# How far ahead the weights of the second stage are rounded and subtracted: counted in split tiles instead of in all tiles

## The chip, the cores and the metric

The kernel runs as one program on the 8 cores of one Trainium2 chip. Every core runs the same instructions on its own share of the tokens (64 of the 512 prompt frames and one of the 8 sample streams), and reads all weights. The metric is the device time of the slowest core, in microseconds (us). A core has a matrix engine (PE, TensorE), a vector engine (DVE, VectorE), an activation engine (ACT, ScalarE), a general engine (POOL, GpSimd) and an engine that here only issues transfers (SP, SyncE). Each works through a queue of its own in order; they meet only at semaphores.

## The reference, cut to what matters

The reference is one layer of a streaming encoder. The second stage computes the mixer inputs and the two attentions. Its weights are 32-bit floats, and its products have to be more exact than one pass of rounded operands.

```python
xm = rmsnorm(x) * (1 + sc1) + sh1
h  = xm @ w_in              # queries, keys and values of both attentions, forget gate, two channel gates
fq, fk, fv, ff, bq, bk, bv, ga, gb = split(h)
ya = forgetting_attention(fq, fk, fv, ff)     # 8 heads x 128
yb = band_attention(bq, bk, bv)               # 8 heads x 128
merged = sigmoid(ga) * (ya @ w_branch_fox) + sigmoid(gb) * (yb @ w_branch_band)
# adaLN rows (c @ w_ada), an output projection and the PEER experts follow
```

## The kernel before

**Stages.** A first stage makes the normalised, modulated input `xm`, as two rounded parts `xm_hi` and `xm_lo`. A second stage makes queries, keys, values, gates and the attentions. A third stage has the branch and output products and the choice of experts, and the last stage gathers expert rows and sums them.

**One stream of weight tiles.** All weights of the first three stages come as tiles of 128x1024 floats (512 KB), in one fixed order, the list `plan`. SP loads them in that order (`WeightStream.load`) into a ring of `RAW` = 8 buffers, `weight_raw`. Tile n can be loaded once tile n-8 has left its buffer.

**Whole and split tiles.** A tile is "whole" or "split". PE multiplies a whole tile as it lies (`next_whole`); its buffer is free when PE has used it. The adaLN tiles and the cached keys and values are whole. A split tile is first cut in two parts, so that three products give the wanted exactness. ACT rounds it into `weight_hi` (`round`, L157), and then DVE or POOL subtracts that from the raw tile into `weight_lo` (`subtract`, L168); the raw buffer is free after the subtraction. There are `SPLIT` = 3 buffers for each part, so ACT can round split tile j only when PE has used split tile j-3. Key and value tiles are subtracted on POOL, query and gate tiles on DVE.

**The order of the second stage.** `second_schedule` writes out a list of steps, and PE, ACT and DVE each walk this list and do their share of each step. POOL only subtracts, in one run over the whole stage. There are 8 pairs of heads p, and for each, four steps `kv` (p, m) of two split tiles (96 matmuls, L433). Behind each `kv` come some tiles of other kinds, chosen by p:

- p = 0 and 1: five adaLN tiles (L214).
- p = 2 and 3: five adaLN tiles, then two gate tiles (split, L406 to L408).
- p = 4, and (5, 0): two gate tiles only. Behind (5, 0) come also the eight whole tiles of cached keys (`s_scores`).
- (5, 1) to (7, 0): three adaLN tiles, then two gate tiles. Behind (5, 3) come also the eight whole tiles of cached values (`s_values`).
- (7, 1) to (7, 3): two gate tiles only, then the rest of the gates, with the attention of the last pair and of the sample between them.

After the gate tiles of a step comes a piece of attention for the pair before: `scores`, `turn_v`, `turn`, `values`. Turns of adaLN rows (`ada_turn`) and stores (`kv_store`, `gate_store`, `ada_store`, issued by ACT) stand right behind the `kv` step.

**Who does what in a step.** ACT and DVE first run the splitting ahead, up to a bound reckoned from `at`, the position in the plan behind the tiles of this step, and then do the step's own work. For `kv`, DVE's own work is to copy the result out of PSUM (L876 to L878). PE has two PSUM slots in turn for such results, so it can't take the slot after next before DVE has read the first. For `scores`, DVE takes the maximum, ACT the exponential (L780), and DVE scales (L819, L821). The gates add up in a bank of their own, which DVE copies to `gate_staged` (L869) after eight tiles; PE waits for that before the next gate.

The bound before is `at + 3` for ACT and `at + 2` for DVE, counted in tiles of both kinds.

Of the kernel before, what the change touches and what calls it, by code (L numbers as in the profile page):

```python
# [51 lines left out]
RAW, SPLIT = 8, 3  # L52
# [5 lines left out]
class Chip:  # L58


    def __init__(self, nc, ctx):
        self.nc, self.ctx = nc, ctx
        self.psum = ctx.enter_context(nc.psum_tensor("psum", [P, 8 * WIDE], F32))

        self.out_ready = self.sem("out_ready")
        self.out_read = self.sem("out_read")
        self.filled = 0
        self.emptied = 0
        self.products = 0
        self.full_at = []  # L70
# [34 lines left out]
class WeightStream:  # L105
# [4 lines left out]
    def __init__(self, c, plan):  # L110
        self.c, self.plan = c, plan
        self.raw = c.sb("weight_raw", [P, RAW, TILE])
        self.hi = [c.sb(f"weight_hi{s}", [P, TILE], F32R) for s in range(SPLIT)]
        self.lo = [c.sb(f"weight_lo{s}", [P, TILE], F32R) for s in range(SPLIT)]
        self.loaded = [c.sem(f"weight_loaded{s}") for s in range(RAW)]
        self.rounded = c.sem("weight_rounded")
        self.divided = {who: c.sem(f"weight_divided_{who}") for who in ("pool", "dve")}
        self.split_used, self.whole_used = c.sem("weight_split_used"), c.sem("weight_whole_used")
        self.count = []
        self.cut = []  # L120
        seen = {"whole": 0, "split": 0, "pool": 0, "dve": 0}
        for kind, _ in plan:
            both = "whole" if kind == "whole" else "split"
            self.count.append(seen[both])
            self.cut.append(seen[kind])
            seen[both] += 1
            if kind != "whole":
                seen[kind] += 1
        self.issued = self.cut_hi = self.at = 0
        self.cut_lo = {"pool": 0, "dve": 0}  # L130

    def load(self, sp, until):

        while self.issued < min(until, len(self.plan)):
            n = self.issued
            if n >= RAW:
                before = n - RAW
                kind = self.plan[before][0]
                if kind == "whole":
                    sp.wait_ge(self.whole_used, self.count[before] + 1)  # L140
                else:
                    sp.wait_ge(self.divided[kind], self.cut[before] + 1)
            sp.dma_start(self.raw[:, n % RAW], self.plan[n][1]).then_inc(self.loaded[n % RAW], 16)
            self.issued += 1
# [359 lines left out]
def tiles_of_step(step):  # L504

    return {"forget": 2, "query": WIDE_TILES, "kv": 2, "ada": 1, "gate": 1}.get(
        step[0], (8, 4)[step[1]] if step[0] in ("s_scores", "s_values") else 0)


def second_stage(c, inp, ws, ada, k, xm_hi, xm_lo, y_t, gate_rows, proj, logf_out):  # L510
# [4 lines left out]
    with ExitStack() as tmp:  # L515
# [42 lines left out]
        with nc.Block() as block:  # L558
            @block.sync
            def _(sp):  # L560
                ws.load(sp, ws.mix_from + RAW)
# [190 lines left out]
            @block.scalar  # L752
            def _(act):
                act.dma_start(past_rows[:, 0:PAST], inp["cache_logf"]).then_inc(past_in, 16)

                act.dma_start(kv[:, 1, :, 0:TP], inp["cum_mask"]).then_inc(cum_in, 16)
                for b in range(2):
                    act.dma_start(bias[:, b, :], inp["band_bias"][b]).then_inc(bias_in[b], 16)
                at = ws.ada_from
                for step in steps:  # L760
                    at += tiles_of_step(step)

                    ws.round(act, min(at + SPLIT, ws.mix_from))
                    name = step[0]
                    if name == "forget":
                        act.wait_ge(f_step, 4)
                        act.activation(ex, ex, ACT.Exp).then_inc(f_act, 1)
                        act.wait_ge(f_act, 1)
                        act.activation(lg[:], ex, ACT.Ln, bias=1.0).then_inc(f_act, 1)
                    elif name == "forget_turn":  # L770
                        act.wait_ge(f_step, 6)
                        act.dma_start(logf_out, lg[:, 0:OWN]).then_inc(logf_stored, 16)
                    elif name == "kv_store":
                        p = step[1]
                        act.wait_ge(c.out_read, emptied["kv", p, 3])
                        act.dma_start(proj[p].rearrange("m p t -> p m t"), kv[:, p % 2, :, 0:OWN]).then_inc(kv_stored[p % 2], 16)
                    elif name == "scores":
                        i = place[step]
                        act.wait_ge(maxed, i + 1)
                        act.activation(prob[:], c.bank(6), ACT.Exp, bias=stat[:, 0:1], accum_out=stat[:, 1:2]).then_inc(exped, 1)  # L780
                        if step[1] == PAIRS - 1:

                            act.wait_ge(exped, i + 1)
                            act.dma_start(k["mask"][:], inp["band_mask"]).then_inc(mask_in, 16)
                        elif PAIRS <= step[1] < 2 * PAIRS - 2:

                            b = step[1] % 2
                            act.dma_start(bias[:, b, :], inp["band_bias"][step[1] - PAIRS + 2]).then_inc(bias_in[b], 16)
                        elif step[1] == 2 * PAIRS - 1:
                            act.dma_start(s_bias[:, 0:L[1]], inp["sample_bias"]).then_inc(s_bias_in, 16)  # L790
                    elif name == "gate_store":
                        act.wait_ge(gate_read, step[1] + 1)
                        act.dma_start(gate_rows[step[1]], staged[:]).then_inc(gate_stored, 16)
                    elif name == "ada_store":
                        ada.store(act, step[1], emptied["ada_turn", step[1]])
                    elif name == "s_scores":
                        i, r = place[step], step[1]
                        act.wait_ge(maxed, i + 1)
                        act.activation(s_prob[:, 0:L[r]], c.bank(4, 3)[:, 0:L[r]], ACT.Exp, bias=stat[:, 0:1],
                                       accum_out=stat[:, 1:2]).then_inc(exped, 1)  # L800
                for b in range(2):
                    act.wait_ge(kv_stored[b], 16 * PAIRS)
                act.wait_ge(gate_stored, 16 * 2 * NBLK)
                act.wait_ge(ada.stored, 16 * (ADA_LATE - ADA_FIRST))
                act.wait_ge(logf_stored, 16)

            @block.vector
            def _(dve):
# [14 lines left out]
                at = ws.ada_from  # L823
                for step in steps:
                    at += tiles_of_step(step)

                    ws.subtract(dve, "dve", min(at + 2, ws.mix_from))
                    name = step[0]
                    if name == "forget":
                        a, b = c.full_slot(dve)  # L830
# [20 lines left out]
                    elif name == "forget_turn":  # L851
                        a, _ = c.full_slot(dve)
                        read(dve.tensor_copy(lp[:], a[:, 0:TP // P * H].rearrange("p (t h) -> p t h", h=H)))
                    elif name == "forget_sum":
                        a, _ = c.full_slot(dve)
                        read(dve.tensor_copy(negf_p[:], a[0:H, :]))
                    elif name == "query":
                        n = step[1]
                        a, _ = c.full_slot(dve)
                        read(dve.tensor_scalar(q_rows[:, n % 2, :], a[0:OWN, :], QK_SCALE, None, ALU.mult))  # L860
                        a, _ = c.full_slot(dve)
# [28 lines left out]
                    elif name == "turn":  # L890
                        a, _ = c.full_slot(dve)
                        read(dve.tensor_copy(prob_t[:].rearrange("p t q -> p (t q)"), a))
                    elif name == "values":
                        r, h0 = head(step[1], 0)
                        a, _ = c.full_slot(dve)
# [11 lines left out]
                    elif name == "s_turn":  # L907
# [6 lines left out]
                        a, _ = c.full_slot(dve)  # L914
                        read(dve.tensor_copy(s_prob_t[0:TS, nk, :], a[0:TS, 0:P]))
                    elif name == "s_values":
                        a, _ = c.full_slot(dve)
                        read(dve.tensor_copy(o_rows[:], a[:, 0:2 * HD]))
                    elif name == "s_back":
                        a, _ = c.full_slot(dve)  # L920
# [606 lines left out]
```

## Time and profile before

| | |
|---|---|
| median of 3 runs | 1701.13 us (1699.88 to 1706.75) |
| the profiled execution's own time | 1711.19 us |
| its span (slowest core, core 1) | 1709.2 us |
| spans of the 8 cores | 1684.5 to 1709.2 us |
| second stage on core 1 | from about 160 to about 938 us |
| PE busy over the span | 1438.3 us (84%) |
| DVE, ACT, POOL busy | 568.9, 272.3, 335.5 us |

The profile is of one execution, which took 10 us more than the median. The busy time of PE includes the overlap of pipelined matmuls. What matters for a change in the second stage is the time in which PE stands idle there, and what it waits for; the shares of the whole span say little about it. "PEclk" is the clock that TensorE was granted, as a share of its full 2.4 GHz.

### The profile page before, as it was taken

The numbers are of one execution on the slowest core, as the hardware profiler recorded it, in microseconds if no ns is written. First come the engines' busy times: TensorE is split into PE (matmuls) and PEld (weight loads), VectorE is DVE, ScalarE is ACT, GpSimd is POOL, SyncE is SP. The second block draws the span as 40 slices with busy tenths as digits, with TensorE's granted clock in tenths as the row PEclk, the third lists the DMA queues.
The fourth block names the chain that finished last, engine by engine and source line by source line (L and its number), as shares of the span: only waits on it lengthen the run. The fifth ranks groups of instructions, "written<-read, shape, count | busy, mean of one in ns | idle before, by whom it ended". The sixth has DMA issues, their size and how long they took to land. (4 is left out here: it accounts for less than half of the span.)

```text
span 1709.2 us, 16650 instructions; the slowest of 8 cores (1684.5 to 1709.2 us)
## 1 busy us (share of the span) xinstructions
PE 1438.3 (84%) x7012; PEld 834.6 (49%) x7012; DVE 568.9 (33%) x860; ACT 272.3 (16%) x362; POOL 335.5 (20%) x244
## 2 busy tenths in 40 slices
PE   2785799999999998988998599796666666999997
PEld 0321567787777795767784133231444443222221
DVE  0035640111323332313335020286777776000002
ACT  0114540111212221122233000011111111000001
POOL 0005022222222222122220000002332332332330
PEclk9987988889999999999999799897999999999999
DMA  9988676767766645574647988575999999999995
GB/s 296 315 265 280 207 225 186 229 201 211 226 233 225 206 145 184 172 246 173 209 136 260 265 292 298 193 251 190 330 344 335 344 333 339 333 343 335 342 336 203
DMA packets 105338, 437.40 MB, mean 256 GB/s; under 512 B 16184, under 2 KB 16448, under 8 KB 84416
## 3 DMA queue, kind: packets, MB, share of 16 engines
q1 hardware_dynamic: 72800, 260.14, 47.6%
q0 software_dynamic: 23040, 167.78, 28.7%
q10 hardware_dynamic: 9424, 8.42, 1.7%
q8 instruction: 55, 0.90, 0.2%
q14 instruction: 19, 0.16, 0.0%
HBM read 430.72 MB, written 5.57 MB: 255 GB/s over the span
## 5 line engine op out<-in xcount | busy, mean ns | idle before, releaser
L168 POOL TENSOR_TENSOR weight_lo<-weight_raw,weight_hi 128x1024 fp32r<-128x1024 f32 x66 | 163.9, 2493 | 551.6 <-ACT weight_hi L157 551.6
L157 ACT ACTIVATE weight_hi<-weight_raw 128x1024 fp32r<-128x1024 f32 x162 | 171.2, 1059 | 540.6 <-PE psum L433 172.1
L1279 PE MATMUL psum<-expert_rows,group_weights 128*32 128x512 f32 x640 | 245.3, 598 | 6.5 <-DVE group_weights L1326 5.4
L433 PE MATMUL psum<-xm_hi,weight_hi 128*128 128x264 f32 x1056 | 224.7, 295 | 17.0 <-POOL weight_lo L168 15.2
L433 PE MATMUL psum<-xm_lo,weight_hi 128*128 128x264 f32 x1056 | 221.6, 292 | 0.0
L433 PE MATMUL psum<-xm_hi,weight_lo 128*128 128x264 f32 x1056 | 221.1, 292 | 0.0
L1269 PE MATMUL psum<-token_hi,pick_token 128*128 128x512 f32 x320 | 135.3, 423 | 86.0 <-DVE hidden L1315 77.1
L1315 DVE CUSTOM_DVE_ANT_0 expert_rows<-expert_rows,psum 128x2048 f32<-128x2048 f32 x80 | 183.0, 2288 | 65.6 <-DMA expert_rows<-in_expert_u,expert_index 64.2
L214 PE MATMUL psum<-weight_raw,const_cond 128*32 128x512 f32 x768 | 146.8, 653 | 58.6 <-DMA weight_raw<-in_w_ada 31.4
L433 PEld LDWEIGHTS psum<-xm_hi,weight_hi 128*128 128x128 f32 x1056 | 171.5, 198 | 28.6 <-issue 26.5
L433 PEld LDWEIGHTS psum<-xm_lo,weight_hi 128*128 128x128 f32 x1056 | 171.6, 198 | 0.0
L433 PEld LDWEIGHTS psum<-xm_hi,weight_lo 128*128 128x128 f32 x1056 | 171.1, 198 | 0.0
L168 DVE TENSOR_TENSOR weight_lo<-weight_raw,weight_hi 128x1024 fp32r<-128x1024 f32 x96 | 142.8, 1504 | 60.2 <-ACT weight_hi L157 60.0
L1279 PEld LDWEIGHTS psum<-expert_rows,group_weights 128*32 128x32 f32 x640 | 63.1, 110 | 188.1 <-issue 151.0
L1270 PE MATMUL psum<-token_lo,pick_token 128*128 128x512 f32 x320 | 126.5, 395 | 0.0
L1269 PEld LDWEIGHTS psum<-token_hi,pick_token 128*128 128x128 f32 x320 | 60.6, 189 | 131.7 <-DVE hidden L1315 110.4
L418 PE MATMUL psum<-weight_raw,mixed 128*80 128x512 f32 x256 | 113.7, 605 | 2.2 <-DVE mixed L1085 2.2
L876 DVE COPY kv_new<-psum 128x16 f32<-128x16 f32 x32 | 5.6, 175 | 314.6 <-PE psum L433 314.6
L1254 POOL DMA_INDIRECT expert_rows<-in_expert_v,expert_index x80 | 74.9, 936 | 175.1 <-PE psum L1279 158.6
L1254 POOL DMA_INDIRECT expert_rows<-in_expert_u,expert_index x80 | 76.5, 956 | 162.5 <-DVE hidden L1315 161.0
L214 PEld LDWEIGHTS psum<-weight_raw,const_cond 128*32 128x32 f32 x768 | 27.2, 114 | 158.8 <-DMA weight_raw<-in_w_ada 80.6
L406 PE MATMUL psum<-weight_hi,xm_hi 128*80 128x512 f32 x192 | 79.3, 413 | 26.7 <-DVE weight_lo L168 25.5
(218 smaller groups left out, 1059.8 us busy)
## 6 DMA issues: line engine op xcount, KB each, us to landing
weight_raw<-in_w_ada SPq DMA_DIRECT2D x192, 512.0 KB, 8.2
weight_raw<-in_w_kv SPq DMA_DIRECT2D x64, 512.0 KB, 9.0
weight_raw<-in_w_gate SPq DMA_DIRECT2D x64, 512.0 KB, 7.8
weight_raw<-in_w_query_in SPq DMA_DIRECT2D x32, 512.0 KB, 6.3
weight_raw<-in_w_branch SPq DMA_DIRECT2D x32, 512.0 KB, 7.6
weight_raw<-in_w_out SPq DMA_DIRECT2D x32, 512.0 KB, 4.9
weight_raw<-in_w_peer_query SPq DMA_DIRECT2D x32, 512.0 KB, 4.8
x_features<-in_x_features SPq DMA_DIRECT2D x4, 1056.0 KB, 21.8
```

The costliest lines, as they stand in the source:

```text
L157: act.activation(self.hi[j % SPLIT][:], self.raw[:, n % RAW], ACT.Copy).then_inc(self.rounded, 1)
L168: eng.tensor_tensor(self.lo[j % SPLIT][:], self.raw[:, n % RAW], self.hi[j % SPLIT][:].bitcast(F32), ALU.subtract).then_inc(self.divided[w ...
L214: mm = pe.matmul(bank[q * QUAD:(q + 1) * QUAD, :], self.cond_act[:, chunk, :], w[:, kk * WIDE:(kk + 1) * WIDE], start=(chunk < 4), stop=(c ...
L406: pe.matmul(out, x_hi(chunk), w_hi[:, at], start=(chunk == 0), stop=False, skip_group_check=True)
L418: mm = pe.matmul(out, x(chunk), w[:, kk * WIDE:(kk + 1) * WIDE], start=(chunk == 0), stop=(chunk == tiles * KPT - 1), skip_group_check=True)
L433: mm = pe.matmul(out[h][:, 0:HALF], w[:, at], x[:, chunk, h * HALF:(h + 1) * HALF], start=(chunk == 0 and j == 0), stop=(chunk == DC - 1 a ...
L876: dve.tensor_copy(new[:, r, m // 2, h, :], a[:, 0:TS])
L1254: pool.indirect_dma_start(out=rows[:, i % RING, :], out_offset=None, in_=table, in_offset=bass.IndirectOffsetOnAxis(ap=idx_t[:, t:t + 1], ...
L1269: pe.matmul(out, one, x_hi[:, at], start=True, stop=False)
L1270: mm = pe.matmul(out, one, x_lo[:, at], start=False, stop=True)
L1279: mm = pe.matmul(c.bank(n)[g * QUAD:(g + 1) * QUAD, :], wide_w[:, t, :], rows[:, i % RING, n * WIDE:(n + 1) * WIDE], start=(t < GROUPS), s ...
L1315: dve.tensor_tensor_reduce(out=rows[:, t % RING, :], in0=rows[:, t % RING, :], in1=c.bank(4 * (t % 2), 4), scale=1.0, scalar=0.0, op0=ALU. ...
```

## The change

The bound is now counted in split tiles: the new function `past_splits` looks for the place in the plan behind which `extra` further split tiles lie, past any whole tiles between, but never more than `RAW` = 8 tiles on. ACT rounds up to three split tiles beyond the step, DVE subtracts those of its own among two beyond it. POOL's run, PE's and SP's are unchanged.

```diff
+    def past_splits(self, at, extra):
+
+        left = sum(kind != "whole" for kind, _ in self.plan[:at]) + extra
+        for n, (kind, _) in enumerate(self.plan):
+            left -= kind != "whole"
+            if left < 0:
+                return min(n, at + RAW)
+        return min(len(self.plan), at + RAW)
...
-                    ws.round(act, min(at + SPLIT, ws.mix_from))
+                    ws.round(act, ws.past_splits(at, SPLIT))
...
-                    ws.subtract(dve, "dve", min(at + 2, ws.mix_from))
+                    ws.subtract(dve, "dve", ws.past_splits(at, SPLIT - 1))
```

## Rows read from the trace of the kernel before

**Rows 1.** The page: PE's granted clock in 40 slices, in tenths.
```profile
PEclk9987988889999999999999799897999999999999
```

**Rows 2.** Table by stretches, core 1: busy time by engine, PEclk, DMA share, GB/s.
```profile
250.00:410.00 160.00, 160.00 (x1078) 125.72 (x1077) 19.67 (x46) 21.14 (x21) 39.12 (x17) 0.84 0.65 194
410.00:565.00 155.00, 148.22 (x1010) 112.38 (x1007) 45.96 (x61) 32.96 (x34) 39.12 (x16) 0.99 0.71 230
...
538.00:542.00 4.00, 4.00 (x12) 2.41 (x11) 0.86 (x1) 1.06 (x1) 0.95 (x1) 0.60 1.01 394
...
560.00:640.00 80.00, 79.29 (x570) 70.34 (x569) 26.32 (x35) 20.93 (x21) 21.35 (x9) 1.00 0.60 186
```

**Rows 3.** PE's waits, core 1: first 250 to 600 us, then 600 to 850: total, times, longest.
```profile
PE psum L406 <- DVE weight_lo L168: 6.7, 8, 2.0
...
PE psum L406 <- DVE weight_lo L168: 13.0, 12, 2.9
PE psum L433 <- POOL weight_lo L168: 7.4, 3, 4.3
```

**Rows 4.** The same waits from 410 to 860 us, on core 5.
```profile
PE psum L406 <- DVE weight_lo L168: 17.9, 19, 2.9
```

**Rows 5.** Timeline after kv (6, 2): start, duration, engine, operation [idle before <- releaser].
```profile
791.51 1.91 PE L214 MATMUL psum<-weight_raw,const_cond 128*32 128x512 f32 x12
791.62 0.17 DVE L876 COPY kv_new<-psum 128x16 f32<-128x16 f32 x1 [10.39 <-PE psum L433]
...
792.61 0.69 DVE L226 COPY ada_rows<-psum 128x512 f32<-128x512 f32 x1
792.82 2.35 POOL L168 TENSOR_TENSOR weight_lo<-weight_raw,weight_hi 128x1024 fp32r<-128x1024 f32 x1 [13.22 <-ACT weight_hi L157]
793.22 4.16 DVE L168 TENSOR_TENSOR weight_lo<-weight_raw,weight_hi 128x1024 fp32r<-128x1024 f32 x2
796.30 0.46 PE L406 MATMUL psum<-weight_hi,xm_hi 128*80 128x512 f32 x1 [2.88 <-DVE weight_lo L168]
...
799.12 0.60 PE L654 MATMUL psum<-const_ident,prob 128*128 128x128 f32 x4
```

**Rows 6.** Timeline around kv (4, 0), where no adaLN tile stands before the gate tiles.
```profile
571.09 1.23 DVE L168 TENSOR_TENSOR weight_lo<-weight_raw,weight_hi 128x1024 fp32r<-128x1024 f32 x1 [4.37 <-ACT weight_hi L157]
...
577.57 0.46 PE L406 MATMUL psum<-weight_hi,xm_hi 128*80 128x512 f32 x1
...
579.30 0.69 DVE L257 COPY ada_staged<-psum 80x512 f32<-80x512 f32 x1 [2.64 <-DMA ada_tokens<-ada_staged]
```

**Rows 7.** Timeline before kv (6, 0), behind the tiles of cached values.
```profile
731.59 1.06 ACT L157 ACTIVATE weight_hi<-weight_raw 128x1024 fp32r<-128x1024 f32 x1 [18.40 <-DMA weight_raw<-in_w_kv]
...
735.22 0.78 PE L433 MATMUL psum<-xm_hi,weight_hi 128*128 128x264 f32 x2 [4.31 <-POOL weight_lo L168]
```

**Rows 8.** Timeline of ACT and PE in pair 2, from its first `scores` on.
```profile
417.11 0.69 ACT L780 ACTIVATE prob<-psum,stat 128x512 f32<-128x512 f32 x1 [3.72 <-DVE stat L817]
...
423.96 1.06 ACT L157 ACTIVATE weight_hi<-weight_raw 128x1024 fp32r<-128x1024 f32 x1 [6.08 <-DMA weight_raw<-in_w_gate]
425.71 1.06 ACT L157 ACTIVATE weight_hi<-weight_raw 128x1024 fp32r<-128x1024 f32 x1 [0.69 <-DMA weight_raw<-in_w_gate]
...
428.19 2.77 PE L214 MATMUL psum<-weight_raw,const_cond 128*32 128x512 f32 x20
...
467.87 1.06 ACT L157 ACTIVATE weight_hi<-weight_raw 128x1024 fp32r<-128x1024 f32 x1 [1.36 <-DMA weight_raw<-in_w_gate]
468.37 2.77 PE L214 MATMUL psum<-weight_raw,const_cond 128*32 128x512 f32 x20
```

**Rows 9.** Timeline at the start of the last gate.
```profile
908.85 0.46 PE L406 MATMUL psum<-weight_hi,xm_hi 128*80 128x512 f32 x1 [0.78 <-DVE gate_staged L869]
909.76 1.06 ACT L157 ACTIVATE weight_hi<-weight_raw 128x1024 fp32r<-128x1024 f32 x1 [3.72 <-DMA weight_raw<-in_w_gate]
...
913.53 0.32 PE L684 MATMUL psum<-kv_new,q_pad 128*32 128x16 f32 x16 [3.06 <-DVE q_pad L901]
```

## The prediction, made before the changed kernel was run

> **What bounds the kernel now.** I read the page first, for one thing: PE's granted clock stands at 9 tenths or more in most of the 40 slices [rows 1], so the time it is busy is work, for the most part at the upper level. Then the table by stretches. From 250 to 410 us, PE has work in all 160 us; from 410 to 565 us it has 148.22 of 155; from 560 to 640 us 79.29 of 80 [rows 2]. DMA is busy 0.60 to 0.71 of these stretches and DVE, ACT and POOL under a third. So PE sets the pace of the second stage, and what can be won there is PE's idle time and nothing else. Third, PE's list of waits. On core 1 it waited for `weight_lo` from DVE, ahead of gate tiles, 8 times for 6.7 us before 600 us and 12 times for 13.0 us up to 850 us: 19.7 us. It waited 7.4 us for `weight_lo` from POOL, ahead of key and value tiles [rows 3]. Between 410 and 860 us the first kind is 17.9 us on core 5 [rows 4], so it belongs to the program and not to one core.
>
> Where it comes from is seen in one step [rows 5]. PE ends the `kv` matmuls at about 791.5 and goes to three adaLN tiles, 1.91 us of work. DVE evicts the `kv` result from 791.62, copies adaLN rows at 792.61, and only at 793.22 begins on the two gate tiles' subtractions, which take 4.16 us together. PE gets to the first gate tile and stands idle 2.88 us. The code says why: in tiles of both kinds, `at + 2` reaches the gate tiles only from the second adaLN step on, behind the eviction. Where no adaLN tile is between, the bound reaches them already at the `kv` step: DVE subtracts at 571.09, in 1.23 us, PE goes to the gate tile at 577.57 with no idle time [rows 6].
>
> **The change, part by part.** I walked the list of steps with both bounds. Nothing is added or removed: the same 162 split tiles are rounded and subtracted, and the transfers are the same in number and order. What moves is this.
>
> 1. *DVE's subtractions of gate tiles.* At 16 `kv` steps (pairs 2 and 3, (5, 1) to (7, 0)), the two gate tiles are now subtracted before the eviction, as in pair 4. ACT can round the second one when PE has used the first tile of this `kv`, about 6 us before its end (half of 96 matmuls; the eviction's wait of 10.39 us in [rows 5] is most of that product). Rounding takes 1.06 us and subtraction 1.23 us [rows 6, 8], so both are ready some 3 us before PE ends the `kv`. All 20 waits go: 19.7 us on core 1, 17.9 on core 5. I leave nothing of them, since pair 4 shows none.
>
> 2. *The subtraction's length.* In [rows 5] two subtractions took 4.16 us beside a POOL subtraction of 2.35 us, against 1.23 us for one by itself [rows 6]. Moved to the middle of `kv`, they miss POOL's, which starts at its end. That is the reason for part of the 19.7 us and adds nothing to it. The Trainium skill (SBUF — State Buffer, "Who interferes with whom") says that a DVE operation with two SBUF inputs and a GpSimd operation that reads SBUF share a port, and that the second one blocks until the first is done. By this rule the pair takes what is left of POOL's 2.35 us and then twice the lone time, 1.95 + 2.46 = 4.4 us; the trace's 4.16 agrees. If each subtraction instead always took the 2.08 us of this pair, they would still be ready in time.
>
> 3. *The clock.* Right after one of these waits, the granted clock in 538 to 542 us is 0.60 on average, between TensorE's levels of 1.2 and 2.4 GHz [rows 2]: 4 x 0.40 = 1.6 us of full-speed work lost. With the wait gone I take this as won; bounds 0 and, if other cores lose it twice, 3.2 us.
>
> 4. *ACT's rounding goes ahead of its other work.* Rounding for the next step now stands before the exponential of `scores` and before the stores. The tile it waits for can be late: in pair 2, `scores` was exponentiated at 417.11 and the next gate tile arrived for 423.96 [rows 8], so the exponential moves by some 8 us. Behind it on DVE are the softmax's scaling, the next subtractions and the next eviction. PE needs that probability only two steps on, and the eviction when it takes the slot after next, 799.12 - 791.5 = 7.6 us after `kv`'s end [rows 5]. Working pair 2 through from [rows 8]: rounding ends at 425.0, the exponential takes 0.69, the tile that was rounded at 425.71 is now rounded by 426.8, two subtractions of 1.23 end by 429.4 and the eviction, about 1 us (791.62 to 792.61 in [rows 5]), by 430.4. That `kv` ended at 428.2, and its slot is needed at 428.2 + 7.6 = 435.8. Cost nothing; the cover is 5.4 us a step. Stores of adaLN rows move behind `kv`'s end too; pair 4 shows DVE held 2.64 us by one, and PE not held [rows 6].
>
> 5. *Loads.* A gate tile's raw buffer comes free some microseconds sooner, so the tile eight on can be asked for sooner. I book nothing for it.
>
> 6. *The last gate.* Here, all of one kind, the bound now skips the four cached key tiles. DVE must subtract the next gate tile before it stages the finished gate. That tile's rounding starts at 909.76, on landing [rows 9]: rounded 910.8, subtracted 912.1, staged 912.8 (0.69 us), so PE starts the last gate at 912.9, not 908.85. It then waits again for `q_pad` behind another subtraction, until 914.5 instead of 913.53 [rows 9]. Cost 1.0 us; bounds 0 and 4.1 us, the whole shift of the gate.
>
> 7. *What stays.* The 7.4 us for POOL [rows 3] stay: at 731.59 ACT began on the tile at once when DMA had landed it, and PE had been waiting [rows 7]. Neither the ring nor its release by PE is touched.
>
> Sum for core 1: -19.7 - 1.6 + 1.0 = -20.3 us. With the 17.9 us of core 5, -18.5. The stages behind start when this one ends and load their weights by a ring which PE and the subtractions release, so they move up whole. I take -19: 1711.2 to 1692 for the profiled execution. That execution took 10 us more than the median; the waits depend on the order of steps and not on those 10 us, so I take the same 19 us from the median of 1701.13: **1682 us**.
>
> **The rivals.** *A, part of it comes back as lateness of loads, 1689 us.* In pair 2 a gate tile was rounded from 467.87, just on landing, and PE ended the `kv` at 468.37 [rows 8]. It would be rounded and subtracted by 470.2 (1.06 + 1.23), 0.9 us before PE has done 2.77 us of adaLN tiles. Steps that get shorter by a microsecond could find the tile not there. If that eats all of the 6.7 us of pairs 2 and 3 [rows 3], 12 us are won. For it: landing was this close. Against it: item 5, and DMA at 0.71.
>
> *B, no change, 1701 us: the change moves work that PE does not wait for.* ACT might reach the gate tiles no sooner, since it still needs their landing and PE's release, and the 19.7 us would return as the same waits under another name, 0 us won. For it: ACT's roundings in pair 2 begin on a landing [rows 8]. Against it: in [rows 5] DVE begins at 793.22 right behind its own copies, so it was its queue and not the tile that was late.
>
> *C, slower, 1724 us.* The eviction now stands behind ACT's wait for a landing. Its slack is 5.4 us (item 4), and 19 us over 16 steps are 1.2 us a step, so it decides when landings slip by more than 6.6 us a step. At 8 us it costs 16 x (8 - 5.4) = 42 us, less 19: 23 us slower. Against it: landings follow PE's own pace.
>
> *D, the clock, 1715 us.* The clock of 250 to 410 us was 0.84 on average with PE full [rows 2]; denser work later could bring that on again. At 0.81 the 148 us of PE's work from 410 to 565 would take 34 us more, 15 after the gain. Against it: from 560 to 640 us PE was 99% busy at a clock of 1.00 [rows 2]. The Trainium skill (TensorE: Matmul & The Clock Gate, "Seeing it yourself") says that a current limit takes a die to 13/16 of its clock once three of its cores run dense matmuls, and holds it while the load lasts. The trace agrees with such a level before 410 us and disagrees about the holding, as the row at 560 us shows.
>
> **How the numbers follow.** The forecast (1677 to 1688) 0.72, A (1688 to 1696) 0.14, B 0.07, C 0.05, D 0.02. Range 1675 to 1694: below by the upper bound of the clock term and by core 1's waits, above by A and the bound of item 6. What a measurement of this kernel can tell from no change is 0.5%, 8.5 us. Faster by more: the forecast and most of A, 0.84. Within: B and the rest of A, 0.09. Slower: C and D, 0.07.
>
> **What would show it.** In the list of PE's waits, `weight_lo` from DVE between 410 and 860 us falls from 19.7 to under 2 us; POOL's 7.4 stays. DVE's subtractions of gate tiles lie in the middle of `kv`, near 1.23 us each. The drop of the clock near 540 us is gone. The wait for `gate_staged` grows from 0.78 to about 5 us. The second stage ends near 918 us on the slowest core instead of 938. I am wrong if PE waits for `out_read` behind L878, or if new waits for DMA landings stand in pairs 2 and 3.

## The result, and the profile after

The changed kernel took 1679.97 us, median of 4 runs (1678.7 to 1681.85), beside 1702.05 us for the kernel before on the same chip (4 runs, 1699.88 to 1706.75). The ratio is 0.9857, 95% interval 0.9826 to 0.9888. On another chip it was 1673.95 against 1695.0 us, ratio 0.9881 (0.9857 to 0.9906). So 21 to 22 us were won; the forecast was 19 us, 1682 us. Some executions of several kernels below ran some per cent longer, with the cores of one die at a lower clock; ratios, intervals and medians leave these out, and a ratio is not exactly the quotient of the medians beside it.

First, PE's longest remaining waits from 410 to 860 us, on the slowest core of the changed kernel (core 3). Its lines are numbered 9 higher, so L415 answers to L406, L442 to L433, L177 to L168. Columns: total, times, longest.

```profile
PE psum L442 <- POOL weight_lo L177: 7.4, 4, 4.0
PE psum L747 <- DMA weight_raw<-in_fox_v: 3.5, 3, 1.8
PE psum L693 <- DVE q_pad L910: 2.5, 1, 2.5
```

The wait for `weight_lo` from DVE ahead of the gate tiles, 19.7 us in [rows 3], isn't in the list any more; on the other cores it is gone or one wait of 0.5 us. The wait for POOL stands where it was, at 7.4 us. Next the table by stretches, for the same core.

```profile
250.00:410.00 160.00, 160.00 (x1180) 127.41 (x1180) 21.57 (x48) 23.80 (x24) 44.15 (x19) 1.00 0.62 228
410.00:565.00 155.00, 155.00 (x1075) 119.80 (x1074) 43.16 (x69) 36.25 (x39) 38.06 (x16) 1.00 0.69 240
```

From 410 to 565 us PE now has work all the time, where it had 148.22 us in [rows 2]. The first row warns about the two profiles: this execution had a clock of 1.00 in a stretch where core 1 had 0.84 before, and PE did 1180 matmuls in it instead of 1078. That is not the change. The spans of the two profiled executions differ by 32.6 us (1709.2 and 1676.6). Before, the six cores with this clock had second stages of 764.5 to 771.7 us, and the two at 1.00 had 752.4 and 748.3, so the part beyond 22 us goes with the clock.

The step that showed the cause before is now this, behind kv (6, 2), on the timeline of all engines:

```profile
753.57 1.06 ACT L166 ACTIVATE weight_hi<-weight_raw 128x1024 fp32r<-128x1024 f32 x1 [3.87 <-DMA weight_raw<-in_w_gate]
754.67 1.23 DVE L177 TENSOR_TENSOR weight_lo<-weight_raw,weight_hi 128x1024 fp32r<-128x1024 f32 x1 [2.54 <-ACT weight_hi L166]
756.75 1.06 ACT L166 ACTIVATE weight_hi<-weight_raw 128x1024 fp32r<-128x1024 f32 x1 [2.12 <-PE psum L442]
757.84 1.22 DVE L177 TENSOR_TENSOR weight_lo<-weight_raw,weight_hi 128x1024 fp32r<-128x1024 f32 x1 [1.95 <-ACT weight_hi L166]
762.45 1.91 PE L223 MATMUL psum<-weight_raw,const_cond 128*32 128x512 f32 x12
762.56 0.17 DVE L885 COPY kv_new<-psum 128x16 f32<-128x16 f32 x1 [3.49 <-PE psum L442]
...
763.76 2.39 POOL L177 TENSOR_TENSOR weight_lo<-weight_raw,weight_hi 128x1024 fp32r<-128x1024 f32 x1 [11.60 <-ACT weight_hi L166]
764.29 0.46 PE L415 MATMUL psum<-weight_hi,xm_hi 128*80 128x512 f32 x1
...
767.48 0.49 PE L442 MATMUL psum<-xm_hi,weight_hi 128*128 128x264 f32 x2
```

Both subtractions lie inside the `kv`, 1.23 and 1.22 us long instead of 4.16 for the pair [rows 5]. The second waited for ACT, and ACT for PE's use of a buffer. PE ends the `kv` at 762.45, and the gate tile at 764.29 has no idle time ahead of it. The next `kv`, which takes the slot after next, starts at 767.48, so 5.0 us after the end of this one. The drop of the clock that the prediction expected to vanish is gone as well: from 538 to 542 us the clock is 1.00 here, where it was 0.60 [rows 2].

In pair 2, where the prediction worked the exponential and the eviction through, the same core shows:

```profile
409.38 1.06 ACT L166 ACTIVATE weight_hi<-weight_raw 128x1024 fp32r<-128x1024 f32 x1 [8.34 <-DMA weight_raw<-in_w_gate]
410.35 0.67 ACT L789 ACTIVATE prob<-psum,stat 128x512 f32<-128x512 f32 x1
...
411.75 2.35 DVE L177 TENSOR_TENSOR weight_lo<-weight_raw,weight_hi 128x1024 fp32r<-128x1024 f32 x2
414.27 2.77 PE L223 MATMUL psum<-weight_raw,const_cond 128*32 128x512 f32 x20
414.38 0.18 DVE L885 COPY kv_new<-psum 128x16 f32<-128x16 f32 x1 [0.28 <-PE psum L442]
...
420.59 0.49 PE L442 MATMUL psum<-xm_hi,weight_hi 128*128 128x264 f32 x2
```

The exponential stands behind the rounding of a tile that landed late, as foreseen. DVE had been free for 0.28 us when the `kv` ended, so the eviction was on time. Here, behind five adaLN tiles, the next `kv` starts 6.3 us after the end of this one.

At the last gate, which answers to [rows 9]:

```profile
873.50 1.06 ACT L166 ACTIVATE weight_hi<-weight_raw 128x1024 fp32r<-128x1024 f32 x1 [2.79 <-DMA weight_raw<-in_w_gate]
...
876.47 0.71 PE L415 MATMUL psum<-weight_hi,xm_hi 128*80 128x512 f32 x1 [3.73 <-DVE gate_staged L878]
...
877.83 0.63 PE L415 MATMUL psum<-weight_hi,xm_hi 128*80 128x512 f32 x1
...
879.24 0.41 PE L693 MATMUL psum<-kv_new,q_pad 128*32 128x16 f32 x16
```

The wait for `gate_staged` grew from 0.78 to 3.73 us (3.0 to 4.9 over the eight cores), and the wait for `q_pad` behind it, 3.06 us before, is gone: 3.84 us in sum before, 3.73 after. But the waits are not all. Behind the longer one the granted clock is 0.50 from 876.4 to 879.2 us, and a matmul of the gate tile takes 0.63 us. Before, at a clock of 1.00, it took 0.39:

```profile
909.62 0.39 PE L406 MATMUL psum<-weight_hi,xm_hi 128*80 128x512 f32 x1
```

From the start of the last matmul of the gate before to the first product with `q_pad` it was 5.9 us (core 1 before) and is 6.9 us (core 3 after); over the eight cores the mean goes from 5.0 to 6.0 us, and the waits in it from 3.0 to 3.6. So this place costs 1.0 us: 0.6 of waits and 0.4 of slower matmuls in the mean, and slower matmuls alone on core 3 beside core 1.

Last, the length of the second stage, from PE's first `kv`-form matmul to its first matmul of the third stage. One pair of rows shows how it is read, of core 3 of the changed kernel: 902.91 - 172.10 = 730.8 us.

```profile
172.10 0.78 PE L442 MATMUL psum<-xm_hi,weight_hi 128*128 128x264 f32 x2 [7.25 <-POOL weight_lo L177]
...
902.91 13.93 PE L427 MATMUL psum<-weight_raw,mixer_out 128*80 128x512 f32 x32 [0.87 <-PEq L567]
```

Over the 8 cores of the changed kernel the mean is 728.6 us. Before, on the two cores whose clock was 1.00 from 250 to 410 us (cores 6 and 7), it is 750.3 us. The 21.7 us between them are the whole of the gain, so nothing that can be measured was lost or won behind the stage. The prediction expected the stage to end near 918 us on the slowest core; 902.91 is 15 us earlier, for the most part by the early clock.

### The profile page after: what moved, and what is told of

It is laid out like the page before. It is cut to its first block and busy times, and to the rows that moved or that the text cites. A ratio compares the mean times of both kernels' runs of the same rounds, so it can differ in the third digit from the quotient of the medians.

```text
span 1676.6 us, 16650 instructions; the slowest of 8 cores (1660.5 to 1676.6 us)
## 1 busy us (share of the span) xinstructions
PE 1418.3 (85%) x7012; PEld 823.4 (49%) x7012; DVE 548.6 (33%) x860; ACT 271.8 (16%) x362; POOL 328.9 (20%) x244
## 5 line engine op out<-in xcount | busy, mean ns | idle before, releaser
L177 POOL TENSOR_TENSOR weight_lo<-weight_raw,weight_hi 128x1024 fp32r<-128x1024 f32 x66 | 157.3, 2392 | 517.7 <-ACT weight_hi L166 517.7
L442 PE MATMUL psum<-xm_hi,weight_hi 128*128 128x264 f32 x1056 | 220.4, 290 | 16.4 <-POOL weight_lo L177 14.6
L442 PE MATMUL psum<-xm_lo,weight_hi 128*128 128x264 f32 x1056 | 217.0, 287 | 0.0
L442 PE MATMUL psum<-xm_hi,weight_lo 128*128 128x264 f32 x1056 | 216.9, 287 | 0.0
L223 PE MATMUL psum<-weight_raw,const_cond 128*32 128x512 f32 x768 | 144.5, 648 | 59.4 <-DMA weight_raw<-in_w_ada 32.6
L442 PEld LDWEIGHTS psum<-xm_hi,weight_hi 128*128 128x128 f32 x1056 | 166.4, 191 | 27.5 <-issue 25.3
L177 DVE TENSOR_TENSOR weight_lo<-weight_raw,weight_hi 128x1024 fp32r<-128x1024 f32 x96 | 123.1, 1290 | 157.3 <-ACT weight_hi L166 156.8
L442 PEld LDWEIGHTS psum<-xm_lo,weight_hi 128*128 128x128 f32 x1056 | 165.9, 191 | 0.0
L442 PEld LDWEIGHTS psum<-xm_hi,weight_lo 128*128 128x128 f32 x1056 | 165.5, 191 | 0.0
L415 PE MATMUL psum<-weight_hi,xm_hi 128*80 128x512 f32 x192 | 78.7, 410 | 9.7 <-DVE weight_lo L177 5.7
```

The lines of the kernel that those rows point to most:

```text
L177: eng.tensor_tensor(self.lo[j % SPLIT][:], self.raw[:, n % RAW], self.hi[j % SPLIT][:].bitcast(F32), ALU.subtract).then_inc(self.divided[w ...
L223: mm = pe.matmul(bank[q * QUAD:(q + 1) * QUAD, :], self.cond_act[:, chunk, :], w[:, kk * WIDE:(kk + 1) * WIDE], start=(chunk < 4), stop=(c ...
L415: pe.matmul(out, x_hi(chunk), w_hi[:, at], start=(chunk == 0), stop=False, skip_group_check=True)
L442: mm = pe.matmul(out[h][:, 0:HALF], w[:, at], x[:, chunk, h * HALF:(h + 1) * HALF], start=(chunk == 0 and j == 0), stop=(chunk == DC - 1 a ...
```

## The experiments

Besides the theory of the prediction (the subtractions stood behind other work in DVE's queue), three things had to be told apart: whether ACT's half of the change matters, how much of the waits was only the slowing of DVE beside POOL, and whether the eviction has the slack that the prediction reckoned with. All times are medians, beside runs of the kernel before on the same chip. The first two edits are shown against the changed kernel. "Stage" is the mean over 8 cores of the length of the second stage, read as above.

**ACT's bound alone.**

```diff
-                    ws.subtract(dve, "dve", ws.past_splits(at, SPLIT - 1))
+                    ws.subtract(dve, "dve", min(at + 2, ws.mix_from))
```

> Only ACT's bound is the new one; DVE's is as before. Theory (DVE's place in its queue: the gate tiles' subtractions stood behind the eviction of the kv result): nothing is won, 1700 us within 4, and PE still waits some 18 to 20 us for weight_lo from DVE between 410 and 860 us. Rival (rounding was late, or the transfers gain from it): most of the 20 us is won already here, about 1682 us.

1693.0 us against 1693.92, ratio 1.000 (0.999 to 1.0011), stage 750.2 us. PE's wait, on core 6:

```profile
PE psum L415 <- DVE weight_lo L177: 20.1, 20, 2.9
```

Rounding further ahead wins nothing by itself. The row also says how large the wait is when no core's clock is lowered early: 19.8 to 20.1 us on seven cores and 17.8 on one.

**DVE's bound alone.**

```diff
-                    ws.round(act, ws.past_splits(at, SPLIT))
+                    ws.round(act, min(at + SPLIT, ws.mix_from))
```

> Only DVE's bound is the new one; ACT's is as before. Theory (DVE's place in its queue): all of it is won, 1680 us within 4, and the 18 to 20 us of PE's waits for DVE between 410 and 860 us are gone. Rival (rounding must run ahead too): 1690 us or more, with DVE held before the evictions by ACT.

1673.1 us, ratio 0.9901 (0.9868 to 0.9935); stage 727.6 us, 22.6 us less than with ACT's bound alone on the same chip. The waits for DVE from 410 to 860 us are gone or, on most cores, one of 0.5 us. So DVE's line is the change, and ACT's is not needed. By the code ACT does nothing of its own in an adaLN step, so it walks on to the next rounding anyway.

These two kernels also show what the 22.6 us are made of, as means over 8 cores. PE's idle time in the stage falls from 51.1 to 31.9 us. Between 410 and 860 us the time in which PE is busy at the lower of its two clock levels falls from 14.8 to 11.9 us, and behind 860 us it grows from 1.3 to 3.0 us; with half the speed at that level, an estimate from these times is 1.5 us won and 0.9 lost. Between 2 and 3 us are left. Part of them is that a wait costs more than its idle time: with no wait, the first gate matmul starts 1.84 us after the first adaLN one (762.45, 764.29), so 0.07 us before the adaLN tiles' 1.91 us are over.

**POOL held back.** The kernel before, with this in `subtract`:

```diff
             j = self.count[n]
+            if who == "pool" and [k for k, _ in self.plan[n - 3:n]] == ["whole", "dve", "dve"]:
+                eng.wait_ge(self.split_used, self.count[n - 2] + 1)
             eng.wait_ge(self.rounded, j + 1)
```

> The kernel before, but POOL's subtraction of the key or value tile behind two gate tiles waits until PE has used the first of them, so that it no longer runs beside DVE's two subtractions; DVE's order is as before. Theory (the place in DVE's queue is the cause, the slowing beside POOL only adds to it): each pair of DVE's subtractions shrinks from 3.3 to 4.5 us to 2.5 us, PE still waits at most gates, about 1.0 us each with three adaLN tiles: 6 to 10 us of the 18 to 20 stay, 1690 us within 4. Rival (the collision alone is the cause): waits under 2 us, 1681 us.

1679.15 us, ratio 0.9921 (0.9903 to 0.9939); stage 735.5 us, 14.7 us less than with ACT's bound alone. A step shows why (core 4; here L408 and L170 are the gate tiles' matmul and the subtraction):

```profile
765.24 0.69 DVE L228 COPY ada_rows<-psum 128x512 f32<-128x512 f32 x1
765.85 2.35 DVE L170 TENSOR_TENSOR weight_lo<-weight_raw,weight_hi 128x1024 fp32r<-128x1024 f32 x2
...
767.12 0.46 PE L408 MATMUL psum<-weight_hi,xm_hi 128*80 128x512 f32 x1 [1.07 <-DVE weight_lo L170]
```

DVE does the same work in the same place of its queue, and the pair takes 2.35 us, not 4.16 [rows 5]. The waits from 410 to 860 us are these:

```profile
PE psum L435 <- POOL weight_lo L170: 11.0, 7, 4.9
PE psum L408 <- DVE weight_lo L170: 4.0, 10, 1.1
PE psum L686 <- DVE q_pad L903: 2.5, 1, 2.5
PE psum L435 <- DVE prob_t L894: 2.4, 3, 0.8
```

16 of the 20 us of waits for DVE go when only the running beside POOL is taken away, where the expectation had 8 to 14; 4 us are left to the place in the queue. About 4 us came back elsewhere: key and value tiles are ready later on POOL (11.0 against 9 us), and three `kv` waited for a copy of a probability (2.4 us). Both theories were partly right: neither the place nor the collision made the waits of 2 to 3 us alone.

**The gate tiles on POOL.** The kernel before, with both bounds as they were:

```diff
             array, kind = source[step[0]]
+            if step[0] == "gate" and (step[1] in (0, 1, 4) or (3, 2) <= step[1:] < (4, 0) or (5, 0) <= step[1:] < (5, 2)):
+                kind = "pool"
```

> The kernel before, both bounds as before, but the gate tiles of the 16 steps in question are subtracted on POOL, in the order of the plan, and not on DVE. Theory (the cause is that the subtraction stands behind other work in DVE's queue, not how far ahead anything runs): POOL has no other work in its queue, so the waits go as with the change: 1681 us within 4. Rival (the look-ahead itself is what helps): 1695 us or more, since no bound has moved; POOL's 2.4 us for each of four tiles in a step of 18 to 20 us would have to be enough.

1673.2 us, ratio 0.9887 (0.9841 to 0.9934), stage 728.0 us. From 410 to 565 us on core 0:

```profile
410.00:565.00 155.00, 155.00 (x1074) 119.78 (x1073) 27.52 (x54) 35.46 (x36) 66.96 (x29) 1.00 0.74 241
```

PE is busy all the time, DVE 27.5 us instead of 45.96 [rows 2] and POOL 67 instead of 39. ACT's and DVE's bounds have not moved, and the whole gain is there; POOL has no bound, and subtracts a gate tile once it is rounded. So rounding further ahead isn't needed. What helps is that the subtraction no longer stands behind the eviction in one queue and beside POOL's in time; this run takes away both at once and can't tell them apart.

**The eviction made late.** The changed kernel, with k reductions of 512 elements on DVE ahead of the eviction in the 16 steps, k = 4 and 12. Their results aren't used.

```diff
                         a, b = c.full_slot(dve)
+                        if 2 <= p <= 3 or (PAIRS + 1, 1) <= (p, m) <= (2 * PAIRS - 1, 0):
+                            for _ in range(k):
+                                if pauses:
+                                    dve.wait_ge(paused, len(pauses))
+                                dve.tensor_reduce(pause[:], k_ones, AX.X, ALU.max).then_inc(paused, 1)
+                                pauses.append(step)
```

> The changed kernel itself, for a comparison on one chip with the next three. Both theories: 22 us less than the kernel before, 0.987 of it.

> The changed kernel, with 4 reductions of 512 elements (about 0.65 us each, 2.6 us) put on DVE before the eviction of the kv result in the 16 steps in question. They compute nothing that is used. Theory (the eviction has slack): PE needs the slot only at the kv after this one, some 5.3 us after the end of a kv with three adaLN tiles; the eviction then ends 3.6 us after it. Cost under 3 us against the changed kernel. Rival C of the prediction (the eviction is close to PE's path): 16 x 2.6 = about 40 us more.

> As the one before, with 12 reductions, 8 us. Theory: the eviction ends about 9 us after the kv, 3.5 us past the slack of 5.3 us with three adaLN tiles and 1 to 3 us past it with five, so 16 steps cost 30 to 60 us against the changed kernel, seen as waits of PE's kv matmuls for DVE's copies L878 to L887. A rival (slack of 8 us and more, or none at all): under 15 us, or 128 us.

The changed kernel took 1673.95 us. With 4 reductions it took 1674.71 us (ratios 0.9881 and 0.9889, with intervals of about 0.0025 to each side), with 12 it took 1729.59 us, ratio 1.0205 (1.018 to 1.023). On DVE, first of the short kernel (core 2), then of the long one (core 2):

```profile
761.81 2.85 DVE L887 TENSOR_REDUCE pause<-const_ones 128x4 f32<-128x512 f32 x4 [3.49 <-PE psum L442]
764.58 0.17 DVE L893 COPY kv_new<-psum 128x16 f32<-128x16 f32 x1
```

```profile
780.56 8.62 DVE L887 TENSOR_REDUCE pause<-const_ones 128x4 f32<-128x512 f32 x12 [3.49 <-PE psum L442]
789.10 0.16 DVE L893 COPY kv_new<-psum 128x16 f32<-128x16 f32 x1
```

An eviction that is 2.85 us late costs nothing that can be measured, and one that is 8.62 us late costs 55.6 us. In PE's waits for the long kernel it is seen as waits for the copy of `kv_pair`:

```profile
PE psum L442 <- DVE kv_pair L895: 16.9, 5, 4.3
...
PE psum L674 <- DVE kv_pair L895: 4.8, 2, 2.8
```

Seven such rows make 36.8 us, in 12 waits of 2.0 to 4.3 us. So the slack in these 12 places is 8.62 less the wait: 5.2 to 6.6 us behind five adaLN tiles, 4.3 to 5.8 us behind three. The other 4 steps show no such wait. What is left of the 55.6 us, 18.8 us, goes with the clock, here on core 2 of the changed kernel and of the long one:

```profile
410.00:860.00 450.00, 435.50 (x3056) 349.59 (x3055) 127.42 (x195) 104.80 (x108) 104.49 (x44) 0.98 0.60 206
```

```profile
410.00:860.00 450.00, 402.85 (x2664) 321.19 (x2664) 220.31 (x338) 87.55 (x89) 94.21 (x40) 0.92 0.53 184
```

Over 8 cores, the time in which PE is busy at the lower clock level in these 450 us grows from 12.1 to 53.4 us. At half the speed that is about 20 us of lost work, an estimate from these two times.

**Staging before subtracting at the last gate.** The changed kernel, with DVE's order turned round at the one place where the change cost a wait:

```diff
+                    if step in (("gate", 6, 6), ("gate", 6, 7), ("gate", 7, 0)):
+                        ws.subtract(dve, "dve", min(at + 2, ws.mix_from))
+                    elif step != ("s_scores", 1):
-                    ws.subtract(dve, "dve", ws.past_splits(at, SPLIT - 1))
+                        ws.subtract(dve, "dve", ws.past_splits(at, SPLIT - 1))
...
                         dve.tensor_copy(q_pad[...], ...).then_inc(pad_ready, 1)
+                        if r == 1:
+                            ws.subtract(dve, "dve", ws.past_splits(at, SPLIT - 1))
```

> The changed kernel, but around the last gate DVE keeps to the old bound, so that it stages the finished gate and copies q_pad first, and only then subtracts the next two gate tiles, ahead of the sample's softmax. Theory (DVE's place in its queue, applied to the wait for gate_staged of 3.7 us): that wait falls under 1 us, q_pad's stays under 1 us, 3 us less than the changed kernel. Rival (the last gate is held by the landing of its first tiles): the same time as the changed kernel, the wait turns up ahead of the second tile of the last gate.

> The same kernel as pad_first, more rounds. Theory: 3 us less than the changed kernel, 0.986 of the kernel before, and PE's wait for gate_staged 0.8 us on every core.

The first time it was inconclusive, ratio 0.9876 (0.9802 to 0.9951): two of its four executions had a pair of cores at a lowered clock. The table of the profiled one shows core 6 of such a pair, and core 2 beside it.

```profile
410.00:565.00 155.00, 155.00 (x987) 118.92 (x985) 39.30 (x63) 31.60 (x32) 33.39 (x14) 0.85 0.71 227
...
410.00:565.00 155.00, 155.00 (x1075) 119.81 (x1074) 43.56 (x69) 35.66 (x38) 38.11 (x16) 1.00 0.67 240
```

Run again, it took 1669.1 us against 1694.96, ratio 0.985 (0.9836 to 0.9863). The stage is 724.3 us, against 728.4 for the changed kernel on 8 cores. The wait for `gate_staged` is 0.8 us on all eight cores. In the waits from 410 us on, `q_pad` is waited for only once, at its first use. At the last gate stand, on core 1:

```profile
PE psum L415 <- DVE weight_lo L177: 1.2, 2, 0.7
PE psum L747 <- DVE sample_prob_t L929: 1.1, 1, 1.1
PE psum L415 <- DVE gate_staged L881: 0.8, 1, 0.8
```

That is 4 us less in the stage, where 3 us of waits were expected. The low clock behind the long wait is gone too: busy time of PE at the lower level from 860 us to the end of the stage is 3.8 us in the changed kernel and 0.0 here. In the total, measured beside other executions of the kernel before than the changed kernel was, the two intervals just overlap.

**The next wait in line.** With the gate tiles out of the way, the longest single wait of PE is 21.3 us for the branch weights (core 7 of the changed kernel, run again; 18.7 to 21.6 us over the cores). In the third stage, SP asks for the token rows, adaLN rows, gain and keys before it goes on with weights:

```diff
+                ws.load(sp, ws.mix_from + 2 * NBLK * (H // KPT) + RAW)
                 sp.dma_start(x_own[:], inp["x_own"]).then_inc(small_in, 16)
```

> The changed kernel, but in the third stage SP asks for 32 more weight tiles before the token rows, adaLN rows, gain and keys. For the next wait in line, 21 us of PE for the branch weights at the start of that stage. If that wait is the transfers that stand ahead in SP's queue (4.6 MB, some 14 us at 330 GB/s): it falls to 5 to 10 us and the time by 8 to 14 us. If the stretch is bound by the transfers as a whole: the wait moves to a later place, less than 4 us won.

> The two edits together, the changed kernel with DVE's order around the last gate and the later small loads. If both theories hold, 3 us and 8 to 14 us less than the changed kernel: 0.975 to 0.981 of the kernel before. If the stretch is bound by transfers: 0.985 of it.

The first took 1664.98 us, ratio 0.9827 (0.9812 to 0.9842), 9 us less than the changed kernel. Both edits together took 1659.9 us, ratio 0.9794 (0.9781 to 0.9808), which is the best of this study and beats both kernels. In the combined kernel (core 1) the wait for weights is this:

```profile
PE psum L427 <- DMA weight_raw<-in_w_out: 9.6, 1, 9.6
```

It has moved from the branch to the output weights and shrunk from 21.3 to 9.6 us. Both theories of the expectation hold in part: the wait moved on to a later place, and 9 us were won all the same.

## Why the prediction was right

The time was forecast at 1682 us and measured at 1679.97. By its items:

1. *Subtractions before the eviction: right, and slightly too small.* The waits went entirely between 410 and 860 us. The sum took a value between core 1's 19.7 us and core 5's 17.9. Where the clock is undisturbed, seven of eight cores show 19.8 to 20.1 us, so 20 was the number to take.
2. *The subtraction's length: right in the number, too weak in the reading.* The pair fell from 4.16 to 2.45 us. The prediction called the collision with POOL the reason for part of the waits; it is the larger part: 16 of 20 us go with POOL held back. The prediction could have read this from [rows 5]: 4.16 - 2.46 = 1.7 us of the 2.88 us wait. The Trainium skill (SBUF — State Buffer, "Who interferes with whom"), which it weighed, says that the second of the two operations blocks until the first is done. The trace agrees: the pair took 4.16 us beside POOL, 4.4 by that rule, and 2.35 us without POOL.
3. *The clock: right.* By the time at the lower level, 14.8 us with ACT's bound alone and 11.9 with DVE's alone, 1.5 us were won up to 860 us; 1.6 had been booked. The prediction did not book that its own new wait at the last gate brings the low clock back there (item 6).
4. *Rounding ahead of the exponential and the stores: right.* It cost nothing. The slack had a wrong length in it, though. The 7.6 us from the end of `kv` to the slot's next use were read in [rows 5], where 2.88 us of them are the wait that the change removes, and they end at 799.12 with the next slot instead of the one after. In the changed kernel the time is 5.0 us behind three adaLN tiles, and 6.3 us in pair 2, behind five. The cover of 5.4 us, worked out for pair 2, is then 5.4 - (7.6 - 6.3) = 4.1 us. That the experiment's 4.3 to 6.6 us lie around 5.4 bears out the size and not the working.
5. *Loads: nearly right.* Nothing was booked. PE's waits for landings from 410 to 860 us grew from 0.7 to 1.8 us, as the mean of 8 cores.
6. *The last gate: the number right, the way wrong.* Booked +1.0 us, measured +1.0 (from 5.0 to 6.0 us over the eight cores), but by luck. The prediction had PE wait again for `q_pad`. That wait is gone: when the copy came, PE was still on the gate tile. The wait for `gate_staged` did appear, 3.73 us for some 5 foreseen, as the tile was landed sooner behind the gate before it than in [rows 9]. In the mean, 0.6 us are waits (3.0 us before, 3.6 after), and the rest is the gate tile at half the clock, 0.63 us a matmul instead of 0.39, which the prediction did not have.
7. *What stays: right.* 7.4 us before and after.

The term that was mis-sized in the sum is thus the first one. It took 19.7 and 17.9 us of idle time where 20 us stood, and it took a wait to cost only its idle time. With 20 for the first, 1.5 for the clock and 1.0 for the last gate the sum is 20.5 us, and 21.7 were measured. No run takes the remaining 1.2 us apart: that a wait costs more than its idle time adds to the gain, and the later landings of item 5 take from it.

*The rivals.* A (lateness of loads in pairs 2 and 3) did not come: PE is busy 155.00 of 155 us there, and the 1.1 us of item 5 lie further on. B would have shown the waits again under another name, and they aren't there. C needs 4.3 us of lateness or more before it costs anything, and the two evictions shown, at 762.56 and 414.38, were on time. D, the lowered clock, did not come in the eight executions of the changed kernel. On a pair of cores it did in two executions each of the kernels with DVE's bound alone, with the gate tiles on POOL and with staging before subtracting, and in two of 24 of the kernel before, whose profiled execution had it on six cores. Whether denser work makes it more likely no run here shows. Its price of 34 us was about twice too high, as told below.

## What to carry to other kernels

A look-ahead bound that counts all items of a mixed stream looks too short just where other items lie between; count the items that the look-ahead is for. When two short operations on DVE take longer than they do alone (4.16 us for 2.46 here), look for POOL at work at the same time before looking at the order of the queue: keeping them apart in time gave two thirds of this gain, and either moving the work earlier or moving it to the other engine gave all of it. Before putting something ahead of an eviction, work out when the slot is needed again; here there were 4.3 to 6.6 us, and 3 us of it could be spent for nothing. Read that time with the wait left out that the change removes, and where a change leaves PE a wait of some microseconds, look at the clock behind it too.

## What the runs showed of the hardware

A granted clock of about 0.81 came and went while PE stayed fully busy, in stretches of some 160 us, on six cores in one profiled execution and on two in another. With the table's 0.84 or 0.85 over such a stretch PE did 1078 instead of 1180 matmuls in 160 us, and 987 instead of 1075 in 155 us. That is 8 to 9% less work for a clock 15 to 16% lower, or 13 to 14 us; the second stages of the cores with and without it differ by 17 us (767.4 and 750.3). The prediction had assumed that the time goes as the clock.

Behind a single wait of PE the clock can fall to 0.50. At the last gate of the changed kernel it did within a microsecond behind the waits of 3.67 us (core 1), 3.73 (core 3) and 4.91 (core 5), and behind those of 3.30 us (core 4) and 3.01 (core 7) the gate tile's matmuls kept their 0.39 to 0.40 us. The 12 waits of 2.0 to 4.3 us in the long kernel came with 41 us more of busy time at the lower level.
